# Another order of VectorE in the LRU stage, a table of fillers, and half of the gelu projection moved into the stage

### What is the reference?

```python
def dwconv1d(x, w, b, pad): ...                     # depthwise, along the sequence

def rglru_direction(xc, wa, ba, wx, bx, lam, h0, reverse):
    r = jax.nn.sigmoid(block_diag(xc, wa, ba).astype(F32))
    i = jax.nn.sigmoid(block_diag(xc, wx, bx).astype(F32))
    log_a = -RG_C * r * jax.nn.softplus(-lam.astype(F32))
    a = jnp.exp(log_a)
    u = jnp.sqrt(-jnp.expm1(2.0 * log_a)) * (i * xc)
    a_cum, u_cum = lax.associative_scan(_lin_combine, (a, u), reverse=reverse, axis=1)
    h = a_cum * h0[:, None, :] + u_cum
    ...

def trunk_layer(x, cond, h0, p, grid_rows):
    mod = (jax.nn.silu(cond) @ p["w_mod"] + p["b_mod"]).reshape(B, 6, D_MODEL)
    sh1, sc1, g1, sh2, sc2, g2 = [mod[:, k, None, :] for k in range(6)]
    h = rmsnorm(x, p["norm1_g"]) * (1 + sc1) + sh1
    zx, zg, zf, zc, zs, zgate = jnp.split(h @ p["w_in"], SPLIT_POINTS, axis=-1)

    xc = dwconv1d(zx, p["lru_conv_w"], p["lru_conv_b"], LRU_PAD).astype(F32)
    h_f, s_f = rglru_direction(xc, ..., h0[:, 0], False)
    h_b, s_b = rglru_direction(xc, ..., h0[:, 1], True)
    y_a = (jax.nn.gelu(zg) * (h_f + h_b)) @ p["lru_out"]
    yf = jnp.fft.fft2(zf4, axes=(1, 3), norm="ortho").real      # zf in 4 groups of 128
    y_b = yf.reshape(B, L, D_FOURIER) @ p["fourier_out"]
    za, zb = jnp.split(zc, 2, axis=-1)
    uc = dwconv1d(za * jax.nn.sigmoid(zb), p["conf_dw_w"], p["conf_dw_b"], CONF_PAD)
    y_c = jax.nn.silu(layernorm(uc, ...)) @ p["conf_out"]
    xs, bs, cs = jnp.split(zs, 3, axis=-1)
    y_d = (bs * dwconv1d(cs * xs, p["sc_conv_w"], p["sc_conv_b"], SC_PAD)) @ p["sc_out"]
    gates = jax.nn.sigmoid(zgate.reshape(B, L, 4, D_MODEL) + p["b_gate"])
    x = x + g1 * (jnp.sum(gates * jnp.stack([y_a, y_b, y_c, y_d], axis=2), axis=2) @ p["w_o"])

    h2 = rmsnorm(x, p["norm2_g"]) * (1 + sc2) + sh2
    uf = dwconv2d(h2 @ p["ffn_up"], p["ffn_conv_w"], ...)       # 3x3 on the latent grid, 1x3 on context
    ff_a, ff_v = jnp.split(uf, 2, axis=-1)
    x = x + g2 * ((jax.nn.gelu(ff_a) * ff_v) @ p["ffn_down"])
```

### What was edited?

The order in which the engines do the same work changes, and one kind of work changes its engine:

- VectorE begins each chunk with the products and scans of both latent directions of the chunk before and the prompt's product, then pads the next chunk's input, then takes the gate inputs, sums and the prompt's scan. Its fillers come behind all of that, at the chunk's end.
- A written table says which fillers stand at which of the five places. Group 3 of the gelu projection becomes three fillers (`zg.0` to `zg.2`) in chunks 1 to 3; 8 fillers stand in the tail instead of 14.
- Of each st1 filler's two PSUM evictions VectorE keeps one, ScalarE takes the other.
- The weights are loaded in the order in which the new table wants them.
- In the FFN the convolutions of the two latent blocks are cut in taps 0 to 4 and 5 to 8, with up tiles between.

```diff
--- before.py
+++ after.py
@@ -137,7 +137,6 @@
 
 
 BLOCKS = (0, 1, 2)
-ZG_ORDER = ((2, 0), (2, 1), (3, 0), (3, 1), (2, 2), (3, 2))
 CONF_GROUPS = [(0, 9), (9, 9), (18, 9), (27, 4)]
 FFN_TAPS = [(kr, kc) for kr in range(3) for kc in range(3)]
 UNITS = ("F", "B", "P")
@@ -186,45 +185,37 @@
     return [p[:, :, 0:1], p[:, :, 257:258], s[:, 0:18:17, :], s[:, 1:17, 0:1], s[:, 1:17, 65:66]]
 
 
-def fillers(l):
-
-    out = []
-    for g in range(5):
-        if g < 4:
-            out += [("zf", g, b, 8) for b in BLOCKS]
-        if l == 0:
-            out += [("mod", m, 0, 4) for m in ((4 + g,) if g < 4 else (8, 9))]
-        if g:
-            out.append(("st2p", g - 1, 0, 4))
-        if g < 4:
-            out += [("st1", g, b, 2) for b in BLOCKS]
-    out += [("st2", g, hh, 16) for hh in range(2) for g in range(4)]
-    if l == 0:
-        out += [("mod", m, 0, 4) for m in (10, 11)]
-    out += [("zb", c, b, 8) for c in range(4) for b in BLOCKS]
-    out += [("za", c, b, 8) for c in range(4) for b in BLOCKS]
+def table(text):
+
+
+    out = {}
+    for line in text.strip().splitlines():
+        c, places = line.split(":")
+        for s, place in enumerate(places.split("|")):
+            fs = []
+            for word in place.split():
+                name, at = word.split(".")
+                fs.append((name, int(at), 0) if name in ("mod", "st2p", "zg") else (name, int(at[0]), int(at[1])))
+            out["tail" if c == "tail" else (int(c), s)] = fs
     return out
 
 
-TAIL = 14
-PLACES = (8, 8, 10, 10, 10)
+WINDOW = """
+0: zf.00 | zf.01 | mod.4 | st1.00 zf.02 st1.01 | st1.02 zf.10
+1: zf.11 | zf.12 | mod.5 | zg.0 st2p.0 st1.10 zf.20 st1.11 | st1.12 zf.21
+2: zf.22 | st2p.1 st1.20 | mod.6 | zg.1 zf.30 st1.21 zf.31 | st1.22 zf.32
+3: st2p.2 | st2.00 | mod.7 | zg.2 st1.30 st1.31 | st1.32 st2.10
+4: st2p.3 | st2.20 | | st2.30 | st2.01
+5: | st2.11 | mod.8 | st2.21 | st2.31
+6: zb.00 | zb.01 zb.02 | mod.9 mod.10 | zb.10 zb.11 | zb.12 zb.20
+7: zb.21 | zb.22 zb.30 | mod.11 | zb.31 zb.32 za.00 za.01 | za.02 za.10
+tail: za.11 za.12 za.20 za.21 za.22 za.30 za.31 za.32
+"""
 
 
 def shares(l):
 
-    todo = fillers(l)
-    todo, tail = todo[:-TAIL], todo[-TAIL:]
-    total = sum(f[3] for f in todo)
-    out, done, room = {}, 0, 0
-    for c in range(8):
-        for s, n in enumerate(PLACES):
-            room += n
-            out[c, s] = []
-            while todo and done < total * room / (8 * sum(PLACES)):
-                out[c, s].append(todo.pop(0))
-                done += out[c, s][-1][3]
-    out["tail"] = todo + tail
-    return out
+    return {k: [f for f in fs if l == 0 or f[0] != "mod"] for k, fs in table(WINDOW).items()}
 
 
 SHARES = [shares(l) for l in range(DEPTH)]
@@ -401,19 +392,25 @@
             if l_ == 0:
                 for g_ in range(4):
                     q_std(("mod", 0, g_), w_mod[0], g_ * 512)
-            for g_ in (2, 3, 4):
+            for g_ in (2, 4, 3):
                 q_std((l_, "in", g_), w_in[l_], g_ * 512)
             if l_ == 0:
-                for g_ in range(4, 10):
+                for g_ in (4, 5, 6):
                     q_std(("mod", 0, g_), w_mod[0], g_ * 512)
-            for hh_ in range(2):
-                q_std((l_, "dftc", hh_), dftc_d, hh_ * 512)
-                q_std((l_, "dfts", hh_), dfts_d, hh_ * 512)
+            q_std((l_, "dftc", 0), dftc_d, 0)
+            q_std((l_, "dfts", 0), dfts_d, 0)
+            if l_ == 0:
+                q_std(("mod", 0, 7), w_mod[0], 7 * 512)
+            q_std((l_, "dftc", 1), dftc_d, 512)
+            q_std((l_, "dfts", 1), dfts_d, 512)
+            if l_ == 0:
+                for g_ in (8, 9):
+                    q_std(("mod", 0, g_), w_mod[0], g_ * 512)
+            for g_ in (6, 5):
+                q_std((l_, "in", g_), w_in[l_], g_ * 512)
             if l_ == 0:
                 for g_ in (10, 11):
                     q_std(("mod", 0, g_), w_mod[0], g_ * 512)
-            for g_ in (6, 5):
-                q_std((l_, "in", g_), w_in[l_], g_ * 512)
             for hh_ in range(2):
                 q_std((l_, "lruout", hh_), lru_out[l_], hh_ * 512)
                 q_std((l_, "in", 10 + hh_), w_in[l_], (10 + hh_) * 512)
@@ -500,18 +497,17 @@
                                          rhs=rhs[lo:hi], start=first and i_ == 0, stop=last and i_ == n - 1)
                 return i
 
-            def gelu_zg(l):
-                for g, b in ZG_ORDER:
-                    ws = weights(l, "in", g)
-                    for jj in range(4):
-                        c = 4 * (g - 2) + jj
-                        proj(ps[:, take_f("zg", l, c, b), :], ws, jj, l, 1, b).then_inc(*M.up("zg_ps", l, c, b))
-                        if (g, b, jj) == (2, 0, 0) and l:
-                            ones(l, 1, 2, range(4, 8))
-                    if (g, b) == (2, 0) and l == 0:
-                        ones(0, 1, 2, range(8))
-                    if b == 2:
-                        WS.free(("zg_ps", l, c, b), l, "in", g)
+            def gelu_zg(l, g, b):
+                ws = weights(l, "in", g)
+                for jj in range(4):
+                    c = 4 * (g - 2) + jj
+                    proj(ps[:, take_f("zg", l, c, b), :], ws, jj, l, 1, b).then_inc(*M.up("zg_ps", l, c, b))
+                    if (g, b, jj) == (2, 0, 0) and l:
+                        ones(l, 1, 2, range(4, 8))
+                if (g, b) == (2, 0) and l == 0:
+                    ones(0, 1, 2, range(8))
+                if b == 2:
+                    WS.free(("zg_ps", l, c, b), l, "in", g)
 
             def zx(l, c):
                 s = WX.slot(l, c)
@@ -549,8 +545,10 @@
                     BD.free(("lru_ps", l, c, u, 1), l, c)
 
             def filler(l, f):
-                name, g, b, _ = f
-                if name == "zf":
+                name, g, b = f
+                if name == "zg":
+                    gelu_zg(l, 3, g)
+                elif name == "zf":
                     ws = weights(l, "in", 4)
                     proj(ps[:, take_f("zf", l, g, b), :], ws, g, l, 1, b).then_inc(*M.up("zf_ps", l, g, b))
                     if (g, b) == (3, 2):
@@ -568,7 +566,8 @@
                         i.then_inc(*M.up("u_ps", l, g, b, lp))
                     ZF.free(("u_ps", l, g, b, 1), l, g, b)
                 elif name == "st2p":
-                    w.wait_ge(("ut", l, g, 0, 1))
+                    w.wait_ge(("ut0", l, g, 0))
+                    w.wait_ge(("ut1", l, g, 0))
                     w.wait_ge(("d256",))
                     i_ = take_f("yf", l, g, 0)
                     for sq in range(2):
@@ -581,7 +580,8 @@
                     i.then_inc(*M.up("yf_ps", l, g, 0))
                 elif name == "st2":
                     dc, ds = weights(l, "dftc", b), weights(l, "dfts", b)
-                    w.wait_ge(("ut", l, g, 2, 1))
+                    w.wait_ge(("ut0", l, g, 2))
+                    w.wait_ge(("ut1", l, g, 2))
                     i_ = take_f("yf", l, g, 1 + b)
                     for lt in range(8):
                         h.matmul(ps[:, i_, :], lhsT=utS[:, g, lt, 0:128], rhs=dc[:, lt, :], start=lt == 0, stop=False)
@@ -698,34 +698,51 @@
                 if b == 2:
                     WS.free(("up_ps", l, q, 3, b), l, "up", q)
 
-            def ffn_conv(l, q, b):
+            def ffn_taps(l, q, b, t0, t1):
+
                 dg = dgs[DG.slot("ff", l, q)]
-                w.wait_ge(("dg", "ff", l, q))
-                for p in range(4):
-                    w.wait_ge(("ff_pad%d" % (p % 2), l, q, p, 0 if b == 0 else 2))
-                bs = [rows(b, ps[:, take_l("cv", l, q, r, b), :]) for r in range(4)]
                 taps = FFN_TAPS[3:6] if b == 0 else FFN_TAPS
-                conv(bs, dg[:, 3:6, :] if b == 0 else dg, lambda p, tap: grid(fpad[p], b, *tap),
-                     taps).then_inc(*M.up("cv_ps", l, q, b))
-                if b == 2:
-                    DG.free(("cv_ps", l, q, 2), "ff", l, q)
+                o = 3 if b == 0 else 0
+                if t0 == 0:
+                    w.wait_ge(("dg", "ff", l, q))
+                    for p in range(4):
+                        w.wait_ge(("ff_pad%d" % (p % 2), l, q, p, 0 if b == 0 else 2))
+                    for r in range(4):
+                        take_l("cv", l, q, r, b)
+                bs = [rows(b, ps[:, bankL("cv", l, q, r, b), :]) for r in range(4)]
+                i = conv(bs, dg[:, o + t0:o + t1, :], lambda p, tap: grid(fpad[p], b, *tap), taps[t0:t1], t0 == 0,
+                         t1 == len(taps))
+                if t1 == len(taps):
+                    i.then_inc(*M.up("cv_ps", l, q, b))
+                    if b == 2:
+                        DG.free(("cv_ps", l, q, 2), "ff", l, q)
 
             def ffn_up_conv(l):
                 for q in range(12):
                     if q:
-                        ffn_conv(l, q - 1, 0)
+                        ffn_taps(l, q - 1, 0, 0, 3)
                     if q < 11:
```

(116 more changed lines are left out.)

### Where does the old version spend its time?

One profiled execution on the slowest core, in us unless ns is written; L12 is line 12 of the kernel. 1 busy time (PEld: TensorE's weight loads), 2 busy tenths in 40 slices (PEclk: granted clock), 3 DMA queues, 4 the chain that ended last, 5 costly groups with the idle time before them and its releaser, 6 DMA issues.

```text
span 2540.3 us, 49900 instructions; the slowest of 8 cores (2529.1 to 2540.3 us)
## 1 busy us (share of the span) xinstructions
PE 2233.5 (88%) x20360; PEld 1004.2 (40%) x20360; DVE 1136.0 (45%) x1488; ACT 955.0 (38%) x1386; POOL 227.4 (9%) x327
## 2 busy tenths in 40 slices
PE   1876869999999899998989686799999999999997
PEld 0333323344444444454433232233444444444443
DVE  2267784118455422331143778611465562222215
ACT  3575771233323422221155667423332252222211
POOL 1011120000001111110001111000000010101000
PEclk9997879999999999998999888899999999999899
DMA  9646451232633554544463133112235342322222
GB/s 203 91 53 79 57 83 20 35 51 34 150 51 50 70 82 68 85 68 53 79 122 48 19 38 50 24 29 50 34 51 134 50 67 35 47 39 31 35 29 100
DMA packets 162927, 158.56 MB, mean 62 GB/s; under 512 B 27920, under 2 KB 144016, under 8 KB 162704
## 3 DMA queue, kind: packets, MB, share of 16 engines
q0 software_dynamic: 146480, 123.05, 34.2%
q1 hardware_dynamic: 16224, 32.31, 3.8%
HBM read 265.79 MB, written 12.62 MB: 110 GB/s over the span
## 4 chain that ended last, share of the span: by engine, by line
PE 74%; DVE 8%; issue 8%; ACT 7%; DMA 2%; DVEq 0%; POOL 0%; ACTq 0%; POOLq 0%
PE ps L486 42%; PE ps L739 9%; PE ps L499 7%; PE ps L625 7%; PE ps L678 2%; DMA ws<-w_mod 2%; PE ps L530 1%; DVE X L1204 1%; PE ps L546 1%; DVE AM L1172 1%; DVE AM L1267 1%; PE ps L479 1%; DVE X L1191 1%; DVE X L1211 1%; ACT AM L916 1%
## 5 line engine op out<-in xcount | busy, mean ns | idle before, releaser
L486 PE MATMUL ps<-hT,ws 128*128 128x512 bf16 x5184 | 1205.8, 387 | 71.8 <-ACT AM L936 19.4
L486 PEld LDWEIGHTS ps<-hT,ws 128*128 128x128 bf16 x5184 | 504.8, 99 | 723.0 <-issue 165.2
L945 ACT ACTIVATE AM<-ps,dpl 128x512 f32<-128x512 f32 x192 | 131.9, 688 | 484.0 <-PE ps L486 466.3
L625 PE MATMUL ps<-AM,ws 128*128 128x512 bf16 x960 | 239.0, 380 | 0.0
L739 PE MATMUL ps<-AM,ws 128*128 128x512 bf16 x1056 | 233.3, 383 | 2.0 <-ACT AM L1018 2.0
L1331 DVE CAST AM<-ps 128x512 bf16<-128x512 f32 x132 | 91.2, 692 | 275.5 <-PE ps L486 275.5
L1018 ACT ACTIVATE AM<-ps,ppt 128x512 f32<-128x512 f32 x132 | 83.7, 685 | 238.1 <-PE ps L499 238.1
L1340 DVE SCALAR_TENSOR_TENSOR AM<-ps,ppt,AM 128x512 bf16<-128x512 f32 x132 | 93.0, 746 | 178.4 <-ACT AM L1018 178.4
L499 PE MATMUL ps<-AM,dg 32*32 32x512 bf16 x7680 | 135.9, 393 | 36.8 <-issue 26.9
L1008 ACT ACTIVATE AM<-ps 128x512 bf16<-128x512 f32 x132 | 79.0, 600 | 231.4 <-PE ps L486 231.4
L823 ACT ACTIVATE AM<-X 128x512 bf16<-128x512 f32 x120 | 71.4, 624 | 224.2 <-DVE X L1369 162.9
(11 more groups left out here) (123 smaller groups left out, 2114.0 us busy)
## 6 DMA issues: line engine op xcount, KB each, us to landing
ws<-w_in POOLq DMA_DIRECT2D x32, 1024.0 KB, 12.7
ws<-w_mod POOLq DMA_DIRECT2D x24, 1024.0 KB, 11.2
ws<-ffn_up POOLq DMA_DIRECT2D x22, 1024.0 KB, 9.3
X<-xS SPq DMA_DIRECT2D x4, 2048.0 KB, 21.7
ws<-ffn_down POOLq DMA_DIRECT2D x8, 1024.0 KB, 9.4
xkeep<-X SPq DMA_DIRECT2D x3, 2048.0 KB, 7.2
X<-xkeep SPq DMA_DIRECT2D x3, 2048.0 KB, 22.3
X<-xP SPq DMA_DIRECT2D x2, 2048.0 KB, 17.0
```

The source lines that it names most:

```text
L486: i = h.matmul(out, lhsT=ws[:, k, jj * 128:(jj + 1) * 128], rhs=hT[:, k, cols(b)], start=k == 0, stop=k == 7)
L625: i = h.matmul(ps[:, i_, :], lhsT=lhs, rhs=rhs, start=k == 0, stop=k == nk - 1)
L945: h.activation(out=tgs[s], in_=ps[:, bankF("g", l, br, m, b), :], func=AF.Tanh, bias=dcol(l, "hbg", br * 8 + m, 1), scale=0.5).then_inc(*M ...
```

### How fast was the old version?

| | before |
|---|---|
| measured, median of 3 runs | 2706.37 us (2550.9 to 2719.22) |
| the profiled execution's own time | 2541.91 us |
| its span, slowest of 8 cores | 2540.3 us (2529.1 to 2540.3) |
| mean granted TensorE clock, the two dies | 0.948, 0.946 |
| TensorE busy | 2233.5 us, 88% of the span |
| VectorE busy | 1136.0 us, 45% |
| ScalarE busy | 955.0 us, 38% |
| GpSimd busy | 227.4 us, 9% |
| chain of waits that ended last | TensorE 74%, VectorE 8%, issue 8%, ScalarE 7%, DMA 2% |

### What happened to the run time?

Run time went down by 4.4%.

| | before | changed |
|---|---|---|
| median of all executions | 2628.64 us (4) | 2438.93 us (4) |
| lowest | 2549.67 us | 2421.34 us |
| ratio, changed to before | | 0.9555, 95% interval 0.952 to 0.959 |
| span of the profiled execution, slowest core | 2540.3 us | 2438.7 us |
| TensorE busy | 2233.5 us, 88% | 2197.0 us, 90% |

The medians hold executions in which one die ran slower; the ratio leaves those out. It makes the kernel 4.45% faster: 113 us of the 2549.67 us of the kernel before (1 - 0.9555 = 0.0445).

The account below looks back on a forecast made before the run. The prediction took a loop through ScalarE and VectorE, not TensorE, to bound the LRU stages. It summed 2541.9 - 41.5 - 10 + 10 - 2 to about 2498 us, then forecast 2503 us, range 2455 to 2555.

Parts of the forecast that it names:

- That the LRU stages are bound by a loop through ScalarE and VectorE, not by TensorE: Two LRU stages: TensorE busy 36.44 to 46.32 us of 60, following a loop through ScalarE and VectorE.
- Which wait makes the loop: Second layer's LRU stage: the early gated product of the prompt opens the loop that cost ScalarE's squares 21.9 us.
- These cancel but for a loss of 5 us per stage: LRU stages: opened loop against ScalarE's extra work, table changes, late fillers and pads; net loss 10 us in all.
- The feared cost of pads behind the scans: LRU stages: pads now follow the scans with three banks of four full; counted among the costs, no size of its own.
- Gelu tiles moved into the gaps, 41.5 us: LRU stages: 12 gelu tiles per layer from ahead fill TensorE's gaps, gaining 20.8 us per layer, 41.5 in all.
- the order's term: LRU stages: VectorE's early gated product opens the 21.9 us loop; netted against costs to a 5 us loss per stage.
- The shorter tail, 10 us: LRU tail: six more projection tiles move into the window, 10.4 us per layer; half counted, 10 us gained in all.
- FFN, 0 to 5 us: FFN: finer groups act where TensorE waits little; gain of 0 to 5 us, entered as 2 in the sum.
- The slower side: LRU chunks: late fillers make TensorE and VectorE wait in turn, 6 to 8 us per chunk, 2602 us; slower: chance 0.14.

### Why was the prediction right in direction and wrong in size?

**The main cause of the measured 113 us** is VectorE's order in the LRU stages, with the latent recurrences of the chunk before and the next pads at the head of each chunk. With VectorE's whole old order put back and all else as changed, the two stages grew from 254.6 and 248.9 us to 301.9 and 297.4 us, 96 us together, and the kernel's lowest time was 2521.52 us; the kernel before with the FFN part alone had 2519.50 us on the same chip. The FFN part is the rest, 23 us by its stages.

Within the order, one step is enough to lose it. With the two latent recurrences taken apart again, and nothing else but the pads and the sum shifted with them, the changed kernel lost 0.9893 - 0.9555 = 0.034 of the time before, 86 us, and its stages grew to 302.3 and 294.1 us. The mechanism is read from the waits: VectorE works its list in order, and a new chunk's gates come from a chain (ScalarE's input, TensorE's gate matmul, ScalarE's tanh) that ends while VectorE works on the chunk before. Put behind one scan, the gate input waited 50.3 us in the second stage; behind both scans, the prompt's product and the pads, 3.6 us. The old order as a whole lost its time in more places: 11.9 us at this wait, 33.3 us for the tiles of the pads, and 43.5 us of ScalarE's wait for VectorE. That these hang together is seen when the pads alone are put early in the kernel before: VectorE's wait for their tiles fell from 24.5 to 11.8 us, its wait for the gates rose from 15.0 to 27.2 us, and the two stages gained only 11 us.

**That the LRU stages are bound by a loop through ScalarE and VectorE, not by TensorE: right.** TensorE was busy 210 us of the 289 us of the second stage at a clock of 0.85, and another order on VectorE made the stage 40 us shorter with 20.8 us of TensorE work added.

**Which wait makes the loop: wrong.** The prediction read it from ScalarE's wait of 21.9 us for VectorE's gated product of the prompt. With that product alone put back late the stages grew by only 1.2 and 5.4 us, and the wait came back as 4.5 us. So it was mostly a sign that VectorE came late. What VectorE itself had waited for, the gates (15.0 us) and the tiles of the pads (29.9 us), stands among VectorE's waits of the same stage, which the prediction did not use; that these made it late is a reading of the waits, not shown by a run of its own.

**"These cancel but for a loss of 5 us per stage": this is the step that failed.** The gain of the new order was set against ScalarE's extra copies and gelus, and banks held longer, and taken as slightly less than these costs, without a row that says how much a gap costs the loop. Measured, it is a gain of about 50 us per stage. The stages became 29.1 and 40.1 us shorter with 20.8 us of gelu work added to each, and 47.3 and 52.9 us shorter with the gelu tiles left ahead of the stage. The feared cost of pads behind the scans was of the wrong sign: with the pads back at the chunk's end alone the kernel took 0.9667 of the time before instead of 0.9555, and VectorE waited 32.8 us in the second stage for TensorE's last tiles instead of 6.9 us.

**Gelu tiles moved into the gaps, 41.5 us: mis-sized.** The stretches ahead did shrink, by 14.4 and 21.1 us. But the tiles take stage time again: with the new order, moved back out, they gave 18.2 and 12.8 us of stage back, so the move is worth 5 us, which the intervals of the two ratios (0.9555 and 0.9574) don't separate. It isn't only that the new order had closed the gaps. With VectorE's old order, where TensorE stood idle 72 us of the second stage, the tiles, the table and the split evictions together made the stretches ahead 13.5 and 20.4 us shorter and the stages 18.2 and 8.4 us longer. Idle time of TensorE in a stage that a loop of waits holds was not free room. The prediction counted it as such. That this error does not show in the result is luck: the order's term was some 100 us too small the other way.

**The shorter tail, 10 us:** not run alone, and not seen as such. The stretch behind the stages became 1.6 and 5.6 us longer, so a part of the stages' gain is only moved over that line.

**FFN, 0 to 5 us: mis-sized, it is 23 us by its stages; the kernel before with the FFN part alone took 0.9884 of its time (0.9836 to 0.9932), 30 us with an interval of 17 to 42.** The prediction asked what TensorE waits for there, and found little. It did not count the idle time that no semaphore explains: in the second FFN five stops of 2.1 to 3.1 us, about 58 us apart, with half clock for 3.4 us behind each (core 5). With the convolution in shorter runs the stops there were 1.2 to 1.8 us and the clock didn't fall (core 6). Each of the five stops held one packet of instructions, and four of them a weight load at work too; a run of 32x32 matmuls uses instructions up fast (128 in 2.02 us). That the stop is a wait for instructions is read from this, not shown by an experiment. The Trainium skill, Runtime: NRT & Kernel Launch, Instruction fetch mechanics, says that a sequencer fetches its instructions in 16 KiB blocks by a DMA queue of its own while it works on the block at hand, and that crossing a block is mostly hidden. The trace agrees with the block's size (queue q8 of the kernel before moved 2.74 MB in 167 packets, 16.4 KB each), and, if the stops are such waits, differs on the hiding in these convolutions, where up to 3.1 us were not hidden.

**The slower side,** 2602 us by fillers at the chunk's end that make TensorE and VectorE wait in turn, did not come. VectorE does wait there, 23.3 us in the second stage for the Fourier tiles, but its idle time in that stage fell from 76 to 47 us in all.

**What stays open:** ScalarE taking half of the Fourier evictions, the table's places, and VectorE's fillers at the chunk's end were not run alone. With VectorE's old order, the first two and the gelu fillers together brought nothing: 2521.52 us, against 2519.50 for the FFN part alone. And in the run with the recurrences apart, the late banks (44.2 us of TensorE's waits) and VectorE's own lost time were not separated, nor was the place of the pads from that of the second recurrence.

### What carries over to other kernels?

On an engine that works in order, put what is ready (the last chunk's scans, copies of tiles that lie in PSUM) ahead of what another engine is only now making; here the whole order was worth 96 us of the two stages, with the same instructions. Don't count an engine's idle time as free room when a loop of waits holds the stage: 20.8 us of TensorE work per layer, moved into such a stage, was worth 5 us in all with the new order, which the intervals don't resolve, and with the old one it, a new table and split evictions together brought nothing. Read all waits of the engine that comes late, not only the wait for it, and expect that one wait taken away turns up at the next place.

### What did the runs show of the hardware?

- TensorE can stand still for 3 us without any semaphore awaited, in a run of 144 matmuls of 32x32 that issue at 128 in 2.02 us. In the second FFN, runs of 80 and 64 with projection tiles between shortened this from 2.7 to 3.1 us to 1.2 to 1.8 us (core 5 before, core 6 changed); in the first FFN one stop of 3.23 us stayed.
- Such stops can cost twice: in the second FFN the granted clock of core 5 went from 2.4 to 1.2 GHz for 3.4 us behind each of five stops of 2.1 to 3.1 us, and behind stops of 1.2 to 1.8 us on core 6 of the changed kernel it did not. It isn't so each time: in the first FFN core 5 had a stop of 3.13 us (1077.5 us) with no fall behind it.
- A stage with less idle time got a higher clock: 0.85 of full speed with TensorE busy 210 of 289 us, 0.95 with 210 of 248 us. So the same busy time held 12 tiles more; as an estimate, 210 x (0.95 - 0.85) = 21 us of work at full speed, the 20.8 us of these tiles.
